# Computing the attention's V with tokens on the partitions, in a two-block transformer kernel on one core

## The diff under test

V is computed with the 512 tokens on the partitions, in four tiles of 128 tokens x 128 features: the X tile is now the stationary operand and 128 columns of the weights are the moving one, so there are 4 x 8 x 3 = 96 matmuls with 128 columns in place of 24 with 512. The four transposes, VT and ScalarE's two passes over V are gone. The norm's factor is needed for each token on a partition: four matmuls with one column (SQS as the stationary operand, ONE as the moving one) sum the squares that way, and a small root and reciprocal make RSV. VectorE writes each V tile in one operation, PSUM x RSV + bias, with the bias row broadcast over the partitions. The PSUM ring of the later tiles, the counts of semaphores and the layout in SBUF are moved to fit.

```diff
...
@@ -54,7 +54,9 @@
 LEVELS = [1, 2, 4, 8, 16, 32, 64]
 PICKED = [0, 0, 0, 0, 0, 4, 6, 7]
 
-R_N = 8
+R_VB = 0
+R_SINK = 128
+R_N = 136
 NR = 3
 N_MC = sum((min(31, (512 - 415 + 128 * qb + 15) // 16) > 0) + (min(31, (512 - 415 + 128 * qb + 15) // 16) < 31) for qb in range(4))
 EXP = "exp_and_others"
...
@@ -97,8 +99,8 @@
 
 XT_PARTS = [(0, 1), (1, 3), (3, 5), (5, 8)]
 XT_OF = [0, 1, 1, 2, 2, 3, 3, 3]
-SCALED_CONV = 6
-SCALED_GATE = 18
+SCALED_CONV = 5
+SCALED_GATE = 17
 
 TILES = {}
 
@@ -113,10 +115,10 @@
     return busy
 
 
-ring((2, 0, 1), [(SLOT_CONV + i, 0, "rsc", SCALED_CONV + i + 1) for i in range(12)]
+ring((1, 2, 0), [(SLOT_CONV + i, 0, "rsc", SCALED_CONV + i + 1) for i in range(12)]
      + [(SLOT_GATE + 3 * n + i, j, name, at + 2 * n + 1 + (i == 1 or j)) for n in range(8)
         for i, j, name, at in ((0, 0, "rsc", SCALED_GATE), (1, 0, "rsc", SCALED_GATE), (2, 0, "bm", 0), (2, 1, "bm", 0))],
-     ring((0, 1, 2, 6), [(SLOT_Q + i, 0, "rsc", i + 1) for i in range(6)]))
+     ring((0, 1, 2, 6), [(SLOT_Q + i, 0, "rsc", i + 1) for i in range(5)]))
 ring((1, 2, 0), [(SLOT_FFN + hf * N_HALF + 2 * j + g, 0, "ub", 4 * (11 * hf + j) + 2 * g + 2)
                  for hf in range(2) for j in range(11) for g in range(2)], {0: ("xl", 12)})
 ring((1, 0), [(at + i, 0, name, i + 1) for at, n, name in (
...
@@ -268,8 +270,8 @@
     en.k(0)
     en.k(1)
     slot(SLOT_V)
-    en.v(0)
-    en.v(1)
+    for t in range(4):
+        en.v(t)
 
     def conv():
         full = None
@@ -287,8 +289,6 @@
 
     def attention():
         for n in range(19):
-            if n == 1:
-                en.v_turn()
             if 1 <= n < 17:
                 en.norm(n - 1)
             if 2 <= n < 18:
...
@@ -599,8 +599,7 @@
         Q = sb("Q", [P, 4, S], F, p1)
         K = sb("K", [P, S], F, p1)
         V = sb("V", [P, 4, 128], F, p1)
-        VT = sb("VT", [P, S], F, p1)
-        sb("pad1", [P, 2 * S], F, p1)
+        sb("pad1", [P, 3 * S], F, p1)
         RST = sb("RST", [P, S], F, p1)
         MH = sb("MH", [P, 8, S], FR, p1)
         ML = sb("ML", [P, 8, S], FR, p1)
@@ -733,6 +732,7 @@
 
         GAINS = [None, GR2, FN]
         NORMED = [None, XS2, H]
+        RSV = st[:, 0:4]
 
         def par(col, n=1):
             return PPt[:, col:col + n]
@@ -841,6 +841,9 @@
                 self.wait_ge("add", 7)
                 self.wait_ge("ec", 3)
                 self.e.matmul(ps[3][:, :], ONE[:, :], SQS[:, 0, :], start=True, stop=True).then_inc(sems["osm"], 1)
+                for t in range(4):
+                    f = self.e.matmul(ps[4][:, t:t + 1], SQS[:, 0, t * P:(t + 1) * P], ONE[:, 0:1], start=True, stop=True)
+                f.then_inc(sems["osm"], 1)
 
             def tile(self, i, part, parts, m):
 
@@ -886,15 +889,10 @@
             def k(self, half):
                 self.tile(SLOT_K, half, 2, 0)
 
-            def v(self, half):
-                self.tile(SLOT_V, half, 2, 0)
-
-            def v_turn(self):
-                self.wait_ge("par", 32)
-                self.wait_ge("qev", 6)
-                for t in range(4):
-                    f = self.e.transpose(ps[7][:, t * P:(t + 1) * P], VT[:, t * P:(t + 1) * P], ID)
-                f.then_inc(sems["osm"], 1)
+            def v(self, t):
+                self.wait_ge("rt", 2)
+                self.wait_ge("rsc", 4)
+                self.rows(SLOT_V, t, XH, XL, 128, 0, range(8), 8)
 
             def qk(self, n):
                 qb, i = divmod(n, 4)
@@ -903,6 +901,7 @@
                     r = slice(64 * j, 64 * j + 64)
                     self.wait_ge("qev", i + 1)
                     self.wait_ge("qev", 5)
+                    self.wait_ge("vev", 2)
                     self.wait_ge("tt", 2 * n + j - 1)
                     self.wait_ge("rt", 1)
                     self.e.matmul(ps[3 + j][:, 0:kn], Q[r, i, qb * 128:qb * 128 + 128], K[r, k0:k0 + kn],
@@ -913,6 +912,7 @@
                 u, nb = n % 4, key_cols(qb)[1] // 128
                 self.wait_ge("psc", 2 * n + 2)
                 self.wait_ge("cp", n)
+                self.wait_ge("vev", 3)
                 self.wait_ge("par", 32)
                 for j in range(2):
                     for c in range(nb):
@@ -926,7 +926,7 @@
                 nb = kn // 128
                 pt = SC[:, n % 4, :, :].rearrange("p j k -> p (j k)")
                 self.wait_ge("cp", n + 1)
-                self.wait_ge("qev", 7)
+                self.wait_ge("vev", 5)
                 self.wait_ge("alo", qb - 1)
                 self.wait_ge("rsc", 4)
                 for c in range(nb):
@@ -1267,6 +1267,8 @@
                 self.wait_ge("osm", 1)
                 self.wait_ge("ec", 1)
                 self.e.activation(RST[:, :], ps[3][:, :], ACT.Sqrt, bias=st[:, 63:64], scale=1.0 / D).then_inc(sems["rt"], 1)
+                self.wait_ge("osm", 2)
+                self.e.activation(RSV, ps[4][:, 0:4], ACT.Sqrt, bias=st[:, 63:64], scale=1.0 / D).then_inc(sems["rt"], 1)
 
             def split(self, i):
                 self.wait_ge(f"w{i % NR}", 16 * (i // NR + 1))
@@ -1304,7 +1306,7 @@
                 self.wait_ge("eps", n)
                 self.e.activation(b, b, ACT.Sqrt, bias=a, scale=1.0 / D).then_inc(sems["rt"], 1)
                 hi = NORMED[m][:, t, 512:1024]
-                self.wait_ge("rs", n + 1)
+                self.wait_ge("rs", n + 2)
                 self.wait_ge("pg", n)
                 self.e.activation(hi, hi, ACT.Identity, scale=b).then_inc(sems["nhi"], 1)
 
@@ -1323,15 +1325,6 @@
                 if half:
                     self.wait_ge("rsc", 5)
                     self.e.activation(K[:, :], K[:, :], ACT.Identity, bias=par(PP_B + 4)).then_inc(sems["qev"], 1)
-
-            def v(self, half):
-                if half:
-                    self.wait_ge("rsc", 6)
-                    self.e.activation(VT[:, :], VT[:, :], ACT.Identity, bias=par(PP_B + 5)).then_inc(sems["qev"], 1)
-
-            def v_turn(self):
-                self.wait_ge("osm", 2)
-                self.e.copy(V[:, :, :], c4(ps[7][:, :])).then_inc(sems["qev"], 1)
 
             def soft(self, n):
                 qb, i = divmod(n, 4)
...
@@ -1674,8 +1667,9 @@
                     self.e.tensor_tensor(SQS[:, 0, :], SQS[:, 0, :], SQS[:, k, :], ALU.add).then_inc(sems["add"], 1)
 
             def roots(self):
-                self.wait_ge("rt", 1)
-                self.e.reciprocal(RST[:, :], RST[:, :]).then_inc(sems["rs"], 1)
+                for n, r in enumerate((RST[:, :], RSV)):
+                    self.wait_ge("rt", n + 1)
+                    self.e.reciprocal(r, r).then_inc(sems["rs"], 1)
 
             def scaled(self, i, dst):
 
@@ -1710,9 +1704,9 @@
             def norm_rest(self, m, t):
                 n, at = 4 * (m - 1) + t + 1, 8 * m + 2 * t
                 b = st[:, at + 1:at + 2]
-                self.wait_ge("rt", n + 1)
+                self.wait_ge("rt", n + 2)
                 self.e.reciprocal(b, b).then_inc(sems["rs"], 1)
-                self.wait_ge("rs", n + 1)
+                self.wait_ge("rs", n + 2)
                 self.wait_ge("g1" if m == 1 else "fn", 16)
                 self.e.scalar_tensor_tensor(NORMED[m][:, t, 0:512], H[:, t, 0:512], b, GAINS[m][:, 0:512],
                                             ALU.mult, ALU.mult).then_inc(sems["nlo"], 1)
@@ -1725,12 +1719,14 @@
                     self.e.tensor_tensor(XL[:, 4 * c:4 * c + 4, t * P:(t + 1) * P], c4(ps[NORM_BANKS[t][c]][:, :]),
                                          hi.bitcast(F), ALU.subtract).then_inc(sems["xl"], 1)
 
-            def v(self, half):
-                if half == 0:
+            def v(self, t):
+                if t == 0:
                     self.wait_ge("par", 32)
-                    self.e.tensor_scalar(nsink, RW[:, :], -1.0, None, ALU.mult).then_inc(sems["vsk"], 1)
-                else:
-                    self.scaled(SLOT_V, VT[:, :])
+                    self.wait_ge("rs", 2)
+                    self.e.tensor_scalar(nsink, RW[:, R_SINK:R_SINK + 8], -1.0, None, ALU.mult).then_inc(sems["vev"], 1)
+                self.wait_ge(*rows_done(0, t, SLOT_V))
+                self.e.scalar_tensor_tensor(V[:, t, :], ps[4 + t][:, 0:128], RSV[:, t:t + 1], RW[:, R_VB:R_VB + 128],
+                                            ALU.mult, ALU.add).then_inc(sems["vev"], 1)
 
             def soft(self, n):
                 qb, i = divmod(n, 4)
@@ -1738,7 +1734,7 @@
                 for j in range(2):
                     h = i + 4 * j
                     self.wait_ge("qk", 2 * n + j + 1)
-                    self.wait_ge("vsk", 1)
+                    self.wait_ge("vev", 1)
                     self.wait_ge("av", n - 3)
                     self.e.tensor_tensor_reduce(SC[:, n % 4, j, 0:kn], ps[3 + j][:, 0:kn],
                                                 C[:, C_BAND + 256 - kn:C_BAND + 256], -0.125, nsink[:, h:h + 1],
...
@@ -2122,7 +2118,7 @@
                     return
```

(18 more changed lines are left out.)

## The program it belongs to

```python
def rms_norm(x, g):
    y = x * lax.rsqrt(jnp.mean(x * x, axis=-1, keepdims=True) + 1e-5)
    return y * g

xn = rms_norm(h, mix_norm[l])                                 # 512 x 1024
proj = jnp.einsum("bsd,dp->bsp", xn, w_in[l]) + b_in[l]
q, k, v, cb, cc, cx, ga, gc = jnp.split(proj, splits, axis=-1)   # v: 512 x 128
attn = sliding_window_attention(q, k, v, sinks[l])            # blocks of 128 queries, 8 heads, 2 KV heads
conv = cb * causal_depthwise_conv(cc * cx, conv_w[l])
...
```

## Baseline

| what | value |
|---|---|
| time, median of 3 runs | 1047.91 us (1047.53 to 1049.62) |
| profiled execution: its time, its span | 1047.91 us, 1046.2 us |
| TensorE matmul (PE) busy | 1033.1 us, 99% of the span, 5377 matmuls |
| weight loads (PEld) busy | 839.0 us, 80% |
| VectorE (DVE) busy | 593.4 us, 57% |
| ScalarE (ACT) busy | 446.6 us, 43% |
| share of PE in the chain that ended last | 87% |
| granted TensorE clock | 0.999 of full speed |

### Profiler output for the unedited kernel

One profiled execution on the slowest core, in us unless ns is written; L12 is line 12 of the kernel. 1 busy time (PEld: TensorE's weight loads), 2 busy tenths in 40 slices (PEclk: granted clock), 3 DMA queues, 4 the chain that ended last, 5 costly groups with the idle time before them and its releaser, 6 DMA issues.

```text
span 1046.2 us, 13795 instructions
## 1 busy us (share of the span) xinstructions
PE 1033.1 (99%) x5377; PEld 839.0 (80%) x5377; DVE 593.4 (57%) x1106; ACT 446.6 (43%) x856; POOL 50.9 (5%) x71
## 2 busy tenths in 40 slices
PE   9999999999999999999999999999999999999997
PEld 7777778888888888888888888899888777777785
DVE  6566764544356666632566663543456673567757
ACT  5455543333345444431244352463245445556640
POOL 0000000000011000000000000126200001000000
PEclk9999999999999999999999999999999999999999
DMA  7511132232331833233232323333211222511012
GB/s 272 184 61 61 61 101 84 99 101 101 123 121 61 290 118 101 101 111 111 62 100 101 101 80 111 131 134 135 81 61 62 61 81 77 205 42 41 22 61 81
DMA packets 29105, 107.01 MB, mean 102 GB/s; under 512 B 3242, under 2 KB 3386, under 8 KB 28400
## 3 DMA queue, kind: packets, MB, share of 16 engines
q1 hardware_dynamic: 24864, 86.13, 24.6%
q0 software_dynamic: 4032, 19.90, 5.4%
q10 hardware_dynamic: 144, 0.10, 0.0%
HBM read 101.37 MB, written 7.36 MB: 104 GB/s over the span
## 4 chain that ended last, share of the span: by engine, by line
PE 87%; DVE 5%; ACT 4%; issue 2%; DMA 1%; SPq 0%; DVEq 0%; ACTq 0%
PE ps L780 26%; PE ps L782 25%; PE ps L781 25%; PE ps L1054 2%; PE ps L1222 2%; PE ps L1205 1%; PE ps L1187 1%; ACT whi L1283 1%; PE ps L1143 1%; PE ps L1106 1%; DVE wlo L1640 1%; ACT SC L1343 1%; DMA XT<-xt 1%; PE ps L1175 1%; DVE SC L1743 0%
## 5 line engine op out<-in xcount | busy, mean ns | idle before, releaser
L780 PE MATMUL ps<-XH,whi 128*128 128x512 f32 (+1 forms) x872 | 340.1, 390 | 1.1 <-DVE XL L1653 0.6
L782 PE MATMUL ps<-XH,wlo 128*128 128x512 f32 (+1 forms) x872 | 330.0, 378 | 0.0
L781 PE MATMUL ps<-XL,whi 128*128 128x512 f32 (+1 forms) x872 | 329.7, 378 | 0.0
L1640 DVE TENSOR_TENSOR wlo<-raw,whi 128x1024 fp32r<-128x1024 f32 (+1 forms) x158 | 191.6, 1218 | 169.9 <-ACT whi L1283 169.4
L780 PEld LDWEIGHTS ps<-XH,whi 128*128 128x128 f32 x872 | 164.0, 188 | 44.8 <-issue 13.8
L1283 ACT CAST whi<-raw 128x1024 fp32r<-128x1024 f32 (+1 forms) x158 | 161.2, 1026 | 90.3 <-PE ps L782 62.9
L782 PEld LDWEIGHTS ps<-XH,wlo 128*128 128x128 f32 x872 | 164.0, 188 | 31.4
L781 PEld LDWEIGHTS ps<-XL,whi 128*128 128x128 f32 x872 | 164.2, 188 | 28.5 <-issue 0.7
L780 PE MATMUL ps<-whi,GH 128*128 128x512 f32 x176 | 68.8, 391 | 0.0
L782 PE MATMUL ps<-whi,GL 128*128 128x512 f32 x176 | 68.5, 389 | 0.0
L781 PE MATMUL ps<-wlo,GH 128*128 128x512 f32 x176 | 68.5, 389 | 0.0
(11 more groups left out here) (305 smaller groups left out, 1313.4 us busy)
## 6 DMA issues: line engine op xcount, KB each, us to landing
raw<-wp SPq DMA_DIRECT2D x150, 512.0 KB, 3.5
vec_dram<-row_dram POOLq DMA_DIRECT2D x1, 3072.0 KB, 14.3
H<-x POOLq DMA_DIRECT2D x1, 2048.0 KB, 8.4
x_dram<-H POOLq DMA_DIRECT2D x1, 2048.0 KB, 7.1
A<-w1c POOLq DMA_DIRECT2D x2, 1024.0 KB, 6.2
A<-x_dram POOLq DMA_DIRECT2D x1, 2048.0 KB, 12.6
y<-A SPq DMA_DIRECT2D x8, 256.0 KB, 2.0
raw<-wp SPq DMA_DIRECT2D x4, 402.0 KB, 3.2
```

Source lines behind the costliest of these rows:

```text
L780: self.e.matmul(o, ah, bh, start=start, stop=False)
L781: self.e.matmul(o, ah, bl, start=False, stop=False)
L782: return self.e.matmul(o, al, bh, start=False, stop=stop)
L1640: self.e.tensor_tensor(wlo[BUF[i]][:, 0:w], raw[i % NR][:, 0:w], whi[BUF[i]][:, 0:w].bitcast(F), ALU.subtract).then_inc(sems["lo"], 1)
```

## On the chip

Slower: a run takes 0.53% more time than it did.

The changed kernel took 1054.24 us (median of 4, 1053.81 to 1054.89) against 1047.76 us (median of 4, 1047.53 to 1049.62): ratio 1.0053, 95% interval 1.0040 to 1.0065, so slower by 6.5 us between the medians. Executions of both kernels fall mostly into two groups about 1.8 us apart, a lower one whose mean granted clock is listed as 0.998 or 0.999 and an upper one with 0.996 or 0.997. The first comparison happened to hold three of the lower group for the kernel before and none for the changed one. Within the lower group the changed kernel takes 1052.0 to 1052.5 us and the kernel before 1047.4 to 1048.1 us: 4.7 to 4.8 us of the 6.5, by the medians, go with the change, and the rest is this mixture.

What follows compares the result with a forecast made beforehand. TensorE, busy 99% of the span, was taken as the bound: 11.3 us (V's new matmuls) + 0.45 (token sums) - 5.45 (old matmuls) - 0.53 (transposes) = +5.8 us, so 1053.7 us, 8 in 10 between 1051.0 and 1056.6.

Steps and rivals of the forecast that it cites:

- the sum: TensorE time added and removed by the change: 11.3 + 0.45 - 5.45 - 0.53 = +5.8 us, so 1053.7 us.
- The load sets the pace: V's 96 matmuls: a quarter of the columns would take 0.06 us, but each 128x128 weight load does not shrink.
- The rival by which the loads hide: V's matmuls at 0.06 us each: 5.8 us, giving +0.2 us, 1048.1 us; up to the sum, about one in eight.
- 0.118 us per matmul: V's projection: 96 matmuls with 128 columns and their own loads add 96 x 0.118 = 11.3 us.
- The still slower pace: V's matmuls: fp32r at 128 columns falls to the 128-column fp32 pace, 14.9/112 = 0.133 us, giving 1055.2 us.
- The token sums, +0.45 us: Four one-column matmuls summing squares per token add 4 x 0.11 = 0.45 us of TensorE time.
- V's projection runs without a gap: TensorE in V's projection before the change: no gap, so TensorE time added or removed is what counts.
- VectorE and ScalarE off the path: ScalarE's two lost passes over V are off the path; VectorE's four small evictions and the small root have slack.
- the banks of V's first two tiles: Attention scores need only these banks back, so VectorE's evictions come with slack; no size given.

## Review

### Why the prediction was right, and which of its terms were not

The prediction was slower by 5.8 us, 1053.7 us; the time was 1054.24 us, 6.5 us more between the medians. The direction, the mechanism and the range held, but the nearness is partly luck: like with like, the change costs 4.7 to 4.8 us. Two terms of the sum were about 1.1 us too high together, and the first comparison holds about 1.8 us that do not come from the change.

**Main cause.** Making V with tokens on the partitions puts four times as many matmuls with a quarter of the columns on an engine that is busy for 99% of the span, and a stream of matmuls that each have their own 128x128 fp32r load goes at about 0.11 us a matmul, though a quarter of the columns would take 0.06. In the trace after the change V's 96 matmuls take 10.67 us, where 24 x 0.227 = 5.45 us were spent; the four transposes that go held TensorE for 0.53 us: 10.67 - 5.45 - 0.53 = 4.69 us. Executions at a mean granted clock of 0.999 read 1052.4 us with the change and 1047.6 us without (medians): 4.8 us. Run again beside each other on one chip, the two kernels had a ratio of 1.0043 (1.0028 to 1.0059), 4.7 us.

**The load sets the pace: right.** With 84 of the 96 matmuls widened to 256 columns and the loads unchanged, V's projection took 11.34 us instead of 10.67. If the columns had set the pace, it would have grown by about 9 us. The rival by which the loads hide and 128 columns take 0.06 us each fell with the first rows of V after the change: only V's second matmul starts 0.06 us behind the one before it, right after the 512-column matmuls of K's tile, and from then on the distance is 0.11 us. That one short distance also speaks against a fixed interval between any two matmuls. No run made the load itself shorter. By the formula of the Trainium skill (page "TensorE: Matmul & The Clock Gate", section "LDWEIGHTS") a load of 128 columns takes an estimated 107 ns, which agrees with the 0.111 us here; the 81 ns of its section "Back-to-back issue gap" does not.

**0.118 us per matmul: too much.** The prediction took the pace of 256-column matmuls, about 0.12 us; the 2-column rows of the same page had 0.11 us, and that was the pace. The term was 11.3 us and measured 10.67. The still slower pace that it held possible, 0.133 us, was busy time divided by the count of 128-column fp32 matmuls, and did not come.

**The token sums, +0.45 us: wrong both ways.** The prediction gave one instruction to each call. Four fp32 calls are eight instructions and take 0.81 us, almost twice as much. The page before had shown it: the kernel's 12 calls with two columns are counted as 24 instructions there. But added alone to the kernel before, they changed the time by nothing that can be measured (ratio 0.9995, 0.9986 to 1.0004): TensorE stood still for 0.5 us ahead of K's tile and waited 0.52 us once in the attention. The added work filled the first of these waits, and the second is 0.2 us in the trace with the sums; why that one is shorter was not tested. That V's projection runs without a gap was true; that there was no gap between the sums and V was assumed, and one row of the timeline before, the first matmul of K's tile at 33.01 us, said otherwise.

**What the sum left out.** With the change the wait ahead of K's tile went (0.5 us), the one in the attention fell by about 0.4 us and one ahead of transposes at 312 us by 0.2, which takes the traces' 10.67 + 0.81 - 5.45 - 0.53 = +5.5 us down to the +4.5 us that they show from the square sums to the last matmul. So the new sums and the shorter waits nearly cancel. In the other direction, the first comparison's medians held different shares of an upper group of executions, about 1.8 us longer, and 4.7 + 1.8 = 6.5. In the two profiled executions of that group TensorE's clock falls to 1.2 GHz for about 3.5 us behind 24 two-column matmuls of the second block, some 690 us after V, which costs about 1.6 us. The kernel before has the upper group too (11 of 17 executions beside the repeat of the changed kernel), so it does not come from the change. What puts one execution into it and not the next stays open: with the two-column matmuls dealt out between wide ones, 5 of 11 executions were still in it.

**VectorE and ScalarE off the path: right.** ScalarE lost two passes over V (0.72 and 0.58 us in the trace before) and VectorE took four evictions of 0.35 us for one of 0.69; after the change no wait of TensorE on V's evictions appears in the view of waits. The prediction has the attention scores wait for the banks of V's first two tiles; the program waits for the first alone, and the last of the four evictions started at 49.4 us, 5 us ahead of those scores.

### What to carry to other kernels

Which operand is stationary is a question of loads: count the matmuls, and price each at the larger of its columns and its load, here 0.11 us for 128 columns of fp32r weights. Turning 512 tokens into the stationary side quadruples the loads, and here four transposes at 0.53 us together were the cheaper way to the other layout. Count also how many instructions one call becomes, from a row of the page before. Before a small addition is put into the sum, look for a wait just behind it: 0.81 us of new TensorE work in front of a 0.5 us gap cost 0.2 us up to the scores and nothing that could be measured in the end.

### What the runs showed of the hardware that was not expected

An fp32 matmul call shows as two instructions in the trace (four calls, x8), each with its own load and 0.10 to 0.11 us apart, so that even one column costs 0.2 us a call; an fp32 transpose shows as one (four, x4). And the same program keeps TensorE's clock at full speed through the middle of its work in one execution and has it at half speed for about 3.5 us in another, at a cost of about 1.6 us, so that medians of four can differ by that alone.
